# A decoder block with a mixture of experts: a sixth pair of experts written out, matmuls on ones at the start, the last weights in smaller loads

## The edit

The first six pairs, not five, are written out. For experts 10 and 11 SyncE issues the first gate/up load of expert 11 ahead of the down loads of expert 10, and the rest in the order of the loop; their down loads go to two places as in the loop. VectorE fills a tile with ones first of all, and TensorE runs seven 128x128 matmuls on it before it waits for the tables and x. The third quarter of the last expert's gate/up weights and the first half of its down weights come in pieces of 1 MB with their own semaphores, and the last transposes of the selection are moved from the middle of the last down product to the place before its start, into bank 2.

```diff
-FIRST = 5
+FIRST = 6
+THREE = 5
@@ sync
+            def dn_two(e, q):
+                sp.wait_ge(dn_used, 2 * e + q - 1)
+                load_dn(e, q, q)
+
+            gu(10)
+            gu(11, [0])
+            dn_two(10, 0)
+            dn_two(10, 1)
+            gu(11, [1, 2, 3])
+            dn_two(11, 0)
+            dn_two(11, 1)
...
-            load_gu_half(j, NE - 2, 1, range(3))
+            load_gu_half(j, NE - 2, 1, range(2))
+            sp.wait_ge(gu_used, j * GUN - 1 + EXTRA)
+            sp.dma_start(gu_ring[:, 12, :], gu_v[:, NE - 1, 2, 0:WS]).then_inc(gu_tail[0], 16)
+            sp.dma_start(gu_ring[:, 13, :], gu_v[:, NE - 1, 2, WS:2 * WS]).then_inc(gu_tail[1], 16)
             sp.wait_ge(gu_used, j * GUN + EXTRA)
...
-            sp.wait_ge(dn_used, j * (2 * DNN) + 1)
-            load_dn(NE - 1, 0, 0)
...
+            for q in range(2):
+                sp.wait_ge(dn_used, j * (2 * DNN) + q + 1)
+                sp.dma_start(dn_ring[:, 2 * q, :], dn_v[:, NE - 1, q, 0:WS]).then_inc(dn_tail[2 * q], 16)
+                if q == 0:
+                    sp.dma_start(dn_ring[:, 1, :], dn_v[:, NE - 1, 0, WS:2 * WS]).then_inc(dn_tail[1], 16)
@@ tensor
+            pe.wait_ge(filler_made, 1)
+            for i in range(7):
+                mm(bank[1][:, 0:P], posm[:, 0, 0:P], posm[:, 0, 0:P], start=True, stop=True)
             pe.wait_ge(tables, 1)
...
-                    if tail and k == 4:
-                        turn_sel(j * 2 + (half + 1))
...
-                elif not last_one:
+                elif last_one:
+                    turn_sel(nth(1, 1), 2)
+                else:
                     gather(j + 2)
@@ vector
+            V.memset(posm[:, 0, 0:P], 1.0).then_inc(filler_made, 1)
             dve.wait_ge(tables, 6)
```

More of the change, by code:

```diff
@@ L146, in moe_block @@
         fw_in = sem("fw_in")
-        gu_tail = [sem(f"gu_tail{i}") for i in range(3)]
-        dn_tail = [sem(f"dn_tail{i}") for i in range(3)]
+        gu_tail = [sem(f"gu_tail{i}") for i in range(5)]
+        dn_tail = [sem(f"dn_tail{i}") for i in range(5)]
         gate_done = sem("gate_done")
@@ L153, in moe_block @@
         tri_made = sem("tri_made")
+        filler_made = sem("filler_made")
         dve_step = sem("dve_step")
@@ L368, in _ @@
             load_dn_both(j, NE - 2, 0)
-            load_gu_half(j, NE - 2, 1, range(3))
+            load_gu_half(j, NE - 2, 1, range(2))
+            sp.wait_ge(gu_used, j * GUN - 1 + EXTRA)
+            sp.dma_start(gu_ring[:, 12, :], gu_v[:, NE - 1, 2, 0:WS]).then_inc(gu_tail[0], 16)
+            sp.dma_start(gu_ring[:, 13, :], gu_v[:, NE - 1, 2, WS:2 * WS]).then_inc(gu_tail[1], 16)
             sp.wait_ge(gu_used, j * GUN + EXTRA)
-            sp.dma_start(gu_ring[:, 14, :], gu_v[:, NE - 1, 3, 0:WS]).then_inc(gu_tail[0], 16)
-            sp.dma_start(gu_ring[:, 15, 0:FF], gu_v[:, NE - 1, 3, WS:WS + FF]).then_inc(gu_tail[1], 16)
-            sp.dma_start(gu_ring[:, 15, FF:WS], gu_v[:, NE - 1, 3, WS + FF:2 * WS]).then_inc(gu_tail[2], 16)
-            sp.wait_ge(dn_used, j * (2 * DNN) + 1)
-            load_dn(NE - 1, 0, 0)
[L376 to L379, removed]
+            sp.dma_start(gu_ring[:, 14, :], gu_v[:, NE - 1, 3, 0:WS]).then_inc(gu_tail[2], 16)
+            sp.dma_start(gu_ring[:, 15, 0:FF], gu_v[:, NE - 1, 3, WS:WS + FF]).then_inc(gu_tail[3], 16)
+            sp.dma_start(gu_ring[:, 15, FF:WS], gu_v[:, NE - 1, 3, WS + FF:2 * WS]).then_inc(gu_tail[4], 16)
+            for q in range(2):
[3 more added lines that the diff above has]
+                    sp.dma_start(dn_ring[:, 1, :], dn_v[:, NE - 1, 0, WS:2 * WS]).then_inc(dn_tail[1], 16)
+            sp.dma_start(dn_ring[:, 3, 0:D], dn_v[:, NE - 1, 1, WS:WS + D]).then_inc(dn_tail[3], 16)
+            sp.dma_start(dn_ring[:, 3, D:WS], dn_v[:, NE - 1, 1, WS + D:2 * WS]).then_inc(dn_tail[4], 16)
             sp.wait_ge(gu_used, j * GUN + EXTRA + 1)
@@ L575, in expert @@
                 if last:
-                    keep_comb(nth(1, 1))
+                    keep_comb(nth(1, 1), 2)
                     keep_y(nth(DNN, DNN))
@@ L871, in gather, with turn_sel @@
                         last.then_inc(gather_done, 1)
-            def turn_sel(v):
+            def turn_sel(v, b=7):
                 pe.wait_ge(selg_ready, v)
                 for a in range(TT):
-                    last = turn(bank[7][:, P * a:P * (a + 1)], selg[:, a, :, :].rearrange("p e n -> p (e n)"))
+                    last = turn(bank[b][:, P * a:P * (a + 1)], selg[:, a, :, :].rearrange("p e n -> p (e n)"))
                 last.then_inc(selT_done, 1)
@@ L929, in gate_up @@
                     s = 4 * half + k // 2
-                    if tail and k == 6:
-                        pe.wait_ge(gu_tail[0], 16)
+                    if tail and 4 <= k < 7:
+                        pe.wait_ge(gu_tail[k - 4], 16)
                     elif k % 2 == 0:
@@ L935, in gate_up @@
                         if tail and k == 7:
-                            pe.wait_ge(gu_tail[1 + b], 16)
+                            pe.wait_ge(gu_tail[3 + b], 16)
                         last = times_gate_up(k, b, half, b0)
@@ L946, in down @@
                     slot, value = loaded[q]
-                    if tail and k == 4:
-                        turn_sel(j * 2 + (half + 1))
-                    if tail and k in (4, 6, 7):
-                        pe.wait_ge(dn_tail[max(0, k - 5)], 16)
+                    if tail:
+                        if k in (0, 2, 4, 6, 7):
+                            pe.wait_ge(dn_tail[{0: 0, 2: 1, 4: 2, 6: 3, 7: 4}[k]], 16)
                     elif k % 4 == 0:
@@ L966, in loop_down @@
             def loop_down(j, half):
-                return [(q, j * 32 + 16 * (half + 8 - 2 * FIRST)) for q in range(2)]
+                return [(q, j * 32 + 16 * (half + 8 - 2 * THREE)) for q in range(2)]
             def down_bias(half):
@@ L1023, in _ @@
             for j in range(1, FIRST):
-                expert(j, 0, first_down(2 * j))
+                expert(j, 0, first_down(2 * j) if j < THREE else loop_down(j, 0))
                 gate_up(j, 1)
-                expert(j, 1, first_down(2 * j + 1))
+                expert(j, 1, first_down(2 * j + 1) if j < THREE else loop_down(j, 1))
                 gate_up(j + 1, 0)
```

## The program it belongs to

```python
# x (1, 256, 1024) float32; 32 experts, top 4 of them for each token
h = rms_norm(x, attn_norm_w)
proj = h @ w_in                                  # (1024, 3072)
mix = concat(diff_attention(...), dilated_attention(...))
x = x + mix @ w_out
h = rms_norm(x, ffn_norm_w)
gates, experts = top_4(softmax)(h @ router_w + router_b)
for e in range(32):                              # only the tokens routed to e
    gu = h[tok] @ w_gate_up[e] + b_gate_up[e]    # (1024, 2048)
    act = (clip(up) + 1) * gate * sigmoid(1.702 * gate)
    y[tok] += (act @ w_down[e] + b_down[e]) * g  # (1024, 1024)
return rms_norm(x + y, final_norm_w)
```

## Baseline

| what | value |
|---|---|
| median of 3 runs | 1075.46 us (1073.94 to 1075.5) |
| profiled execution | 1074.77 us, span 1073.0 us, granted TensorE clock 0.999 |
| TensorE (PE) busy | 1016.6 us, 95% |
| VectorE / ScalarE busy | 228.6 us / 119.2 us |
| DMA | 423.85 MB, mean 395 GB/s over the span |
| TensorE idle for gate/up weights | 35.6 us |
| chain that ended last | PE 58%, DMA 33%, DVE 5%; TensorE's own, but for gaps, from 8 to 93 us |
| TensorE's first transpose of x | 4.35 us, as x lands |
| DMA rate in slices 18 to 39 of 40 | 425 to 430 GB/s |

### Profiler output for the unedited kernel

The page is one execution under the profiler, slowest core; times in us unless marked ns, Lnnn a source line. Parts: engine busy times, 40 slices in busy tenths (PEclk is TensorE's granted clock), DMA queues, the critical chain, the costliest instruction groups (busy, mean ns, idle before and its releaser), DMA issues.

```text
span 1073.0 us, 12212 instructions
## 1 busy us (share of the span) xinstructions
PE 1016.6 (95%) x4963; PEld 435.0 (41%) x4963; DVE 228.6 (21%) x510; ACT 119.2 (11%) x287; POOL 9.4 (1%) x23
## 2 busy tenths in 40 slices
PE   8999999999999999999998989898998989898986
PEld 6686554434343434343433324242433333242422
DVE  4477443111111111111111101121211111111111
ACT  1133420000000000000000000000000000000001
POOL 0000000000000000000000000000000000000000
PEclk9999999999999999999999999999999999999999
DMA  9925559999999999999999999999999999999996
GB/s 320 393 104 240 211 228 388 427 429 426 427 428 428 427 428 423 404 428 428 430 429 429 427 427 429 429 429 429 429 426 428 429 429 429 429 429 426 428 425 247
DMA packets 36970, 423.85 MB, mean 395 GB/s; under 512 B 6144, under 2 KB 6160, under 8 KB 12016
## 3 DMA queue, kind: packets, MB, share of 16 engines
q1 hardware_dynamic: 34896, 422.80, 93.8%
q10 hardware_dynamic: 2048, 0.67, 0.2%
HBM read 422.41 MB, written 1.05 MB: 395 GB/s over the span
## 4 chain that ended last, share of the span: by engine, by line
PE 58%; DMA 33%; DVE 5%; SPq 2%; issue 1%; ACT 1%; POOL 0%; DVEq 0%
DMA gu_ring<-in_w_gate_up_dram 32%; PE psum L906 21%; PE psum L957 15%; PE psum L637 5%; PE psum L868 5%; PE psum L615 3%; PE psum L642 2%; PE psum L742 2%; DVE mixed L1363 1%; DVE mixed L1359 1%; DVE mixed L1361 1%; SPq L266 1%; DMA gu_ring<-in_w_in_dram 1%; PE psum L684 0%; PE psum L892 0%
## 5 line engine op out<-in xcount | busy, mean ns | idle before, releaser
L906 PE MATMUL psum<-gu_ring,mixed 128*64 128x512 f32 x2048 | 453.6, 595 | 35.6 <-DMA gu_ring<-in_w_gate_up_dram 35.6
L906 PEld LDWEIGHTS psum<-gu_ring,mixed 128*64 128x64 f32 x2048 | 140.9, 137 | 326.3 <-issue 253.6
L957 PE MATMUL psum<-dn_ring,mixed 128*64 128x512 f32 x928 | 206.2, 595 | 3.5 <-ACT mixed L555 3.1
L957 PEld LDWEIGHTS psum<-dn_ring,mixed 128*64 128x64 f32 x928 | 64.9, 137 | 127.1 <-issue 123.6
L1359 DVE TENSOR_SCALAR mixed<-psum 128x512 f32<-128x512 f32 x32 | 22.1, 691 | 426.0 <-PE psum L906 426.0
L1316 DVE TENSOR_TENSOR mixed<-posm,iota 128x256 f32<-128x256 f32 x47 | 20.0, 425 | 245.0 <-PE psum L615 244.7
L573 ACT ACTIVATE mixed<-psum 128x512 f32<-128x512 f32 x30 | 17.9, 597 | 449.8 <-PE psum L906 449.8
L887 PE MATMUL psum<-mixed 64*128 64x512 f32 x256 | 63.6, 615 | 0.7 <-ACT mixed L559 0.7
L637 PE MATMUL psum<-gu_ring 128*128 128x256 f32 x256 | 59.3, 390 | 0.5 <-DMA gu_ring<-in_w_in_dram 0.5
L868 PE MATMUL psum<-mixed,xres 128*128 128x128 f32 x480 | 59.0, 281 | 0.0
L868 PEld LDWEIGHTS psum<-mixed,xres 128*128 128x128 f32 x480 | 57.9, 197 | 0.0
(11 more groups left out here) (149 smaller groups left out, 380.5 us busy)
## 6 DMA issues: line engine op xcount, KB each, us to landing
gu_ring<-in_w_gate_up_dram SPq DMA_DIRECT2D x124, 2048.0 KB, 28.3
dn_ring<-in_w_down_dram SPq DMA_DIRECT2D x57, 2048.0 KB, 20.4
mixed<-in_w_down_dram SPq DMA_DIRECT2D x6, 2048.0 KB, 13.2
gu_ring<-in_w_in_dram SPq DMA_DIRECT2D x11, 1024.0 KB, 16.5
gu_ring<-in_w_gate_up_dram SPq DMA_DIRECT2D x6, 1024.0 KB, 8.1
dn_ring<-in_w_out_dram SPq DMA_DIRECT2D x4, 1024.0 KB, 8.8
gu_ring<-in_w_gate_up_dram SPq DMA_DIRECT2D x4, 512.0 KB, 21.8
xres<-in_x_dram SPq DMA_DIRECT2D x2, 512.0 KB, 3.8
```

What stands on the lines that cost most here:

```text
L906: last = mm(bank[b0 + b][CAP * c:CAP * (c + 1), :], xg[:, k, CAP * half:CAP * (half + 1)], gu_ring[:, 8 * half + k, w0:w0 + 512], start=Fa ...
L957: last = mm(bank[4][CAP * c:CAP * (c + 1), :], actT[:, a0:a0 + CAP], dn_slot[slot][:, k // 2 % 2, w0:w0 + 512], start=False, stop=(k == KT ...
```

## Expected

DMA engines moving weights were taken to bound the kernel from about 160 to 1060 us, TensorE's own chain before that. Middle 1.9 + tail 1.5 + front 1.2 = 4.6 us off 1075.46, so 1070.9 us, range 1068.8 to 1073.4.

## On the chip

The kernel needs nearly the same time, 0.35% less.

The changed kernel takes 1071.08 us (median of 7 runs, 1070.58 to 1072.96) against 1075.46 us before (7 runs, 1073.94 to 1075.87). The ratio is 0.9965, 95% interval 0.9956 to 0.9974: 3.8 us less, between 2.8 and 4.7 (the two medians lie 4.4 us apart). The profiled execution took 1070.58 us, span 1068.8 us (before 1074.77 and 1073.0), with a granted TensorE clock of 0.999 as before.

What follows compares the result with a forecast made beforehand.

Steps and rivals of the forecast that it cites:

- Front: Kernel start: matmuls on ones near 1 us bring TensorE's quick rate 3.3 us sooner; 1.2 us of 1.4 us gained.
- the 0.2 us taken off for VectorE being late: Kernel start: of the 1.4 us saved, 1.2 us was taken, as VectorE may be late at the scores.
- Tail: Kernel end: halving the third quarter of the last gate/up weights saves 1.2 us, transposes (0.35 us) slide under ScalarE's copy; 1.5 us.
- Middle: Weight stream near 430 us: one 2 MB gate/up load placed ahead covers the sag, no new sag; gain 1.9 us.
- Slower by a disturbed stream: After the middle: moved, split loads or longer program cost 1% rate over 630 us, 6 us, about 1077 us; slower 0.03.

## Review

### Why the prediction was right, and where it was off

The forecast was 4.6 us less (1070.9 us); 3.8 us less by the ratio of the runs (1071.08 us) was measured. The main cause of the gain is at the two ends of the kernel, not in the middle of its weight stream: the matmuls on ones alone took 1.4 us off (ratio 0.9987, 0.9978 to 0.9996), the smaller last loads with the moved transposes alone 1.4 us (0.9987, 0.9978 to 0.9996), and the changed kernel with its moved load put back in the loop's order still took 3.4 us off (0.9968). Moving the load alone took 0.75 us off (0.9993, 0.9984 to 1.0002). The parts nearly add up to the whole: 1.4 + 1.4 + 0.75 = 3.55 of 3.8 us.

**Front: forecast 1.2 us, right in kind, and near in size partly by luck.** The step said that TensorE works at a low rate until about 12 us, that matmuls on ones from 1 us on bring the quick rate 3.3 us earlier, and that most of the 1.4 us which this saves arrives at the end. With them the first 32 matmuls of the projection take 7.14 to 7.17 us in three traces, without them 8.43 to 9.35 us in five, so the start saves 1.7 us on average. One matmul on ones in place of seven, with 2.66 us of idleness behind it, gained nothing (1.0004) and left 9.35 us. The saving was sized too small in two places. The step took the counts of a window, 4 against 6 or 7, as rates; the matmuls start 427 ns apart in the slow stretch and 216 ns apart behind it, a factor of 2. And the rate rose not at 9 us but before the projection began at 7.9 us (5.83 us in the changed kernel, 6.63 us with the matmuls alone, 11.73 us in the kernel before), so no projection matmul runs slowly. On the other side, the 0.2 us taken off for VectorE being late stood for a loss that came at another place and was larger: with the matmuls alone the lead over the kernel before was still 1.90 us at 433 us, but 1.36 us at 584 us, where TensorE has begun to wait for weights. The errors nearly cancel: 1.2 us forecast, 1.4 us measured. The cause of the slow rate is the clock. The windows print a granted clock of 1.00 there, but in all eight traces the first clock record (full clock, 2.4 GHz) begins within one matmul of the place where their spacing halves, and the stretch ahead of it has no record; its factor of 2 is that of the lower level, 1.2 GHz. The Trainium skill ("TensorE: Matmul & The Clock Gate", What's actually happening) says that the array runs at 1.2 GHz by default and that activity releases it to 2.4 GHz; these traces agree (427 against 216 ns from one matmul to the next).

**Tail: forecast 1.5 us, right as a sum.** The step said that the first half of a split quarter is there when TensorE comes free, which takes the whole wait of 1.2 us away, and that the transposes of the selection (0.35 us) fit under ScalarE's copy. Alone it measured 1.4 us (1.5 us in its own trace, where the lead grows from 0.21 us at 1036 us to 1.67 us at the last norm); in the changed kernel's trace the wait for the last gate/up weights fell from 1.24 to 0.39 us and the lead grew from 3.03 to 4.27 us between 1035 us and the end. The two parts were sized less well than their sum: up to ScalarE's copy of the last activations the tail alone gained 0.88 us (0.37 us of waiting is left), behind it 0.58 us; in the changed kernel these are 0.85 and 0.39 us. No run has the smaller loads or the moved transposes alone.

**Middle: forecast 1.9 us, the step that failed.** "Gain 1.9 us" took the length of the sag in the DMA rate for time at the end. The sag was read rightly (246 and 333 GB/s in two slices of 3 us), and it vanished as told; but with the load moved alone the kernel gained 0.75 us, and putting the order back in the changed kernel cost 0.3 us. In the traces of eight kernels the work from 433 to 1036 us takes 1.15 us less without the sag (601.44 and 601.89 us) than with it (602.57 to 603.12 us). So the term was too large by 0.75 us by the traces, and by 1.15 us or more by the times. Part of the reason is seen, part argued. Seen: TensorE was not waiting when the stream sagged (busy 10.0 of the 10 us from 424 to 434 us); in this stretch of the kernel it waits for weights only from 570 us on, so what counts is when loads land there, and in the kernel with the load moved alone they land 0.8 us earlier near 634 us and 0.6 us earlier near 1045 us, although 1.9 us of stream had been won. The stream itself got nearly all of it: from the 150th to the 400th MB of the kernel it takes 583.7 and 583.8 us without the sag, 585.2 to 585.7 us with it, 1.7 us by the means. Argued: the 16 DMA engines do not all stand at the same place of the stream, a load counts as landed when the last of them is done, and a sag, in which all of them run dry, lets them start level again. In the six kernels with the sag 315.81 to 316.00 MB of weights had begun to move when a given load landed, in the two without it 316.08 and 316.21. The means differ by 0.26 MB, which is 0.6 us at 428 GB/s. Six traces against two, with 0.08 MB between the nearest, are an indication and no proof that the engines' places are the reason, and the trace does not say which engine moved a packet. The Trainium skill ("DMA: Bandwidth & Descriptors", Why a DMA increments its semaphore by 16 and not by 1) says that a transfer runs on up to 16 engines that finish independently and that only all of them together mean that the data are there, which fits this account. By these numbers the 1.9 us lose 0.2 to a stream that was slower by a hair behind the sag (583.7 us from the 160th to the 410th MB, against 583.3 to 583.6 us with the sag) and 0.6 to the later landings, which leaves the 1.1 us seen. Both losses are measured; why they occur stays open.

**Slower by a disturbed stream: did not happen.** The prediction's strongest way to a slower kernel was that the moved and split loads or the longer program cost the stream 1% of its rate. From 720 to 1000 us both kernels move 120.0 MB at 429 GB/s, and writing out the sixth pair alone measured a ratio of 1.0 (0.9991 to 1.0009).

### What to carry to other kernels

Where TensorE starts at the low clock and its data are not there yet, give it matmuls until they are; here seven did it, and one followed by 2.66 us of idleness gained nothing. Where a view of windows prints the full clock at the very start of a kernel, compare the spacing of equal matmuls there with that of later ones. Where the last loads set the end, cut them so that each piece lands as the previous one is used up, and move small work of the critical engine under another engine's step. A dip in the DMA rate need not be worth its length at the end (here 1.15 us of 1.9 by the traces, less by the times); where the engine that uses the data waits only much later, look at when loads land at that place and not at the bytes moved. And measure a stretch between two events of the same work in every trace, so that a luckier start does not count as a gain in the middle.

### What the runs showed of the hardware

- The place where TensorE's rate rises varies from run to run: without the matmuls on ones the first clock record begins at 10.50 to 12.69 us in five traces and the same 32 matmuls take 8.43 to 9.35 us; with them it begins at 5.83 to 6.63 us in three, and they take 7.14 to 7.17 us. One pair of traces gave 1.9 us for a change that measures 1.4.
- Ahead of the first clock record the views print a granted clock of 1.00, while matmuls start 427 ns apart; behind it they start 216 ns apart.
- Transposes also speed up: four of 128x128 took 1.11 us in the kernel before at 6.44 us, 0.65 us in the changed one at 6.20 us.
- The waits for loads of 2 MB in the steady stream repeat to 0.05 us (1.23 to 1.25, 1.04 to 1.08 and 0.64 to 0.69 us) and a pair of experts takes 58.72 to 58.80 us in all kernels, while whole runs of the kernel before spread over 4.2 us (1072.96 to 1077.12 in 33 runs). Differences of a microsecond need the traces and the runs together.
